# Nine of 22 pairs of up projections as two-by-two block products with seven products each

## The chip, the cores and the metric

The program runs on one core of a Trainium2 chip. The metric is the device time of one execution in microseconds (us); lower is better. The core has TensorE (PE in the profile: matmuls, with the loading of weights as PEld), VectorE (DVE), ScalarE (ACT), GpSimd (POOL) and SyncE (SP), which here issues DMAs. Each takes its instructions in order, and they wait for each other by semaphores.

## The reference

The reference is a transformer block, followed by a second part with an Hgrn mixer and a Fourier mixer, all in float32 on 512 tokens of width 1024. The change is in the block's two feed-forward layers:

```
h = modulate(x, norm_w, shift, scale)           # 512 x 1024
gu = einsum('bsd,df->bsf', h, w13)              # w13: 1024 x 5632
g, u = split(gu, 2)                             # each 512 x 2816
x = x + 0.5 * gate * einsum('bsf,fd->bsd', silu(g) * u, w2)
```

The shifts, scales and gates come from a product of one vector with w_ada (1024 x 9216), and from a second such matrix.

## The kernel before

Everything lies with channels on the partitions and tokens along the free axis: hH and hL hold the normalized input as 8 tiles of 128 channels x 512 tokens, split into a high part (fp32r) and a low part, the rest. A product is three matmuls, high x high, high x low and low x high (`products`, L328 to L330). A column tile of w13 is 128 outputs x 1024 inputs, a "slot" of 512 KB; the gate's tile and the up's tile of the same 128 outputs stand one after the other in the stream, and the two are a "pair". There are 22 pairs (44 slots) per feed-forward, then 24 slots of w2 for the down projections.

A slot comes by DMA on SyncE into raw (ring of three), ScalarE copies it to wh (`split_hi`, L319), and VectorE makes wl = raw - wh (`split_lo`, L324). `gemm` has TensorE sum 8 inputs x 3 matmuls of 128x128 by 512 tokens into one PSUM bank. After a pair ScalarE takes the Silu of the gate (L607), VectorE multiplies by the up (L652), ScalarE copies the result to sH (L610) and VectorE makes sL (L654). Three pairs use banks 0 to 5 in turn; the loops `with pe.Fori(1, 7)`, `act.Fori` and `dve.Fori` run over groups of three pairs.

Between these VectorE multiplies tiles of the modulation's matrix by the vector and sums them along the row (`ada_sum`, L760). GpSimd issues the DMAs of these tiles (`ada_load`, L746) into a ring of four; in the feed-forwards that is all it does. In the Hgrn stage (about 1050 to 1950 us) GpSimd and VectorE share elementwise work: L1912, L1906 and L1918 are VectorE's, L2099 and L2086 GpSimd's. In the Fourier stage after it, GpSimd scales weight slots (L2664) while VectorE has small sums (L2562).

The order of the work is written out by hand: each engine's function (`ffn_pe`, `ffn_act`, `ffn_dve`) issues its instructions in the order in which they run.

## Time and profile before

| | |
|---|---|
| median of three timed runs | 2259.44 us (2259.39 to 2260.4) |
| profiled execution | 2260.44 us, span 2258.8 us |
| TensorE busy | 2222.0 us (98%) |
| VectorE, ScalarE, GpSimd busy | 65%, 42%, 20% |
| first feed-forward, pair 3 to the last | about 69.7 to 275.7 us (multiplies at L652) |
| second feed-forward, pair 3 to the last | about 768.7 to 975.1 us |

The profile is of one execution. "Busy" counts the union of an engine's instructions, durations of matmuls overlap, and the distance of two starts is what one matmul costs in a row. A row of a timeline gives start, duration, engine, line, operation, output <- inputs and shape; in brackets is the idle time of the engine before it and what ended it.

### The profile page before, as it was taken

What the parts mean: (1) busy time and instruction counts of PE and PEld (TensorE: products, weight loads), DVE (VectorE), ACT (ScalarE), POOL (GpSimd) and SP (SyncE); (2) the same over time, 40 slices, a digit from 0 to 9 for tenths busy, and PEclk for the clock granted to TensorE, in tenths of its full rate; (3) what the DMA queues carried; (4) which work ended last, traced back from release to release, by engine and by line L of the source; (5) the groups of instructions that cost most, each with busy time, mean ns of one, the idle gap of its engine ahead of it and who ended that gap; (6) DMA issues with size and microseconds to landing.
All of it is one profiled execution on the core that took longest, in us unless ns stands there. A gap on an engine that the chain in (4) does not pass through costs nothing. (4 is left out here: it accounts for less than half of the span.)

```text
span 2258.8 us, 38427 instructions
## 1 busy us (share of the span) xinstructions
PE 2222.0 (98%) x14812; PEld 1845.2 (82%) x14812; DVE 1460.1 (65%) x2080; ACT 944.7 (42%) x1553; POOL 454.4 (20%) x546
## 2 busy tenths in 40 slices
PE   8999999999999999999999999999999999899998
PEld 5888888787788888888888888888888887788887
DVE  5666554766445766535557777676776778757767
ACT  4232322754433322223335554444445555542234
POOL 0111100120000111000034444333334344101102
PEclk9999999999999999999999999999999999999999
DMA  8776553221222666432211112111111121122222
GB/s 323 247 233 225 201 195 133 78 92 58 75 93 94 242 222 233 139 122 94 103 57 57 58 57 67 57 66 58 57 58 65 57 67 57 62 88 98 85 93 75
DMA packets 70639, 256.50 MB, mean 114 GB/s; under 512 B 7648, under 2 KB 7904, under 8 KB 70368
## 3 DMA queue, kind: packets, MB, share of 16 engines
q1 hardware_dynamic: 52048, 186.81, 24.2%
q0 software_dynamic: 18448, 67.66, 8.9%
q8 instruction: 106, 1.74, 0.3%
q14 instruction: 37, 0.30, 0.0%
HBM read 252.34 MB, written 2.10 MB: 113 GB/s over the span
## 5 line engine op out<-in xcount | busy, mean ns | idle before, releaser
L324 DVE TENSOR_TENSOR wl<-raw,wh 128x1024 fp32r<-128x1024 f32 x331 | 419.9, 1269 | 408.6 <-ACT wh L319 403.9
L328 PE MATMUL ps<-hH,wh 128*128 128x512 f32 x1640 | 650.7, 397 | 4.2 <-issue 2.4
L330 PE MATMUL ps<-hH,wl 128*128 128x512 f32 x1640 | 639.7, 390 | 0.0
L329 PE MATMUL ps<-hL,wh 128*128 128x512 f32 x1640 | 638.6, 389 | 0.0
L319 ACT ACTIVATE wh<-raw 128x1024 fp32r<-128x1024 f32 x331 | 348.0, 1052 | 209.5 <-PE ps L330 206.8
L328 PEld LDWEIGHTS ps<-hH,wh 128*128 128x128 f32 x1640 | 308.0, 188 | 70.3 <-issue 7.1
L330 PEld LDWEIGHTS ps<-hH,wl 128*128 128x128 f32 x1640 | 307.8, 188 | 65.9
L329 PEld LDWEIGHTS ps<-hL,wh 128*128 128x128 f32 x1640 | 308.2, 188 | 61.1 <-issue 0.7
L2099 POOL TENSOR_TENSOR XR<-XR,fp 128x512 f32<-128x512 f32 x112 | 148.5, 1326 | 290.6 <-ACT KQ L1777 236.3
L746 POOL DMA_DIRECT2D araw<-in_ada x120 | 63.4, 528 | 421.3 <-DVE araw L760 416.1
L760 DVE SCALAR_TENSOR_TENSOR araw<-araw,c_wide 128x1024 f32<-128x1024 f32 x120 | 140.8, 1220 | 0.0
L328 PE MATMUL ps<-sH,wh 128*128 128x512 f32 x352 | 137.1, 390 | 0.0
L329 PE MATMUL ps<-sL,wh 128*128 128x512 f32 x352 | 136.9, 389 | 0.0
L330 PE MATMUL ps<-sH,wl 128*128 128x512 f32 x352 | 136.9, 389 | 0.0
L1912 DVE TENSOR_TENSOR XL<-XL,fp 128x512 f32<-128x512 f32 x112 | 126.4, 1129 | 5.5 <-ACT KQ L1777 5.0
L610 ACT ACTIVATE sH<-nt 128x512 f32 (+1 forms) x42 | 26.6, 632 | 216.6 <-DVE nt L652 216.6
L328 PE MATMUL ps<-hcH,wh 128*128 128x256 f32 x384 | 111.7, 291 | 0.0
L1775 ACT ACTIVATE KQ<-XL 128x512 f32<-128x512 f32 x80 | 52.0, 650 | 142.2 <-DVE XL L1912 74.1
L329 PE MATMUL ps<-hcL,wh 128*128 128x256 f32 x384 | 108.6, 283 | 0.0
L330 PE MATMUL ps<-hcH,wl 128*128 128x256 f32 x384 | 108.5, 283 | 0.0
L1918 DVE COPY_PREDICATED scT<-mask,ps 128x512 f32<-128x512 uint8 x128 | 94.9, 741 | 12.7 <-PE ps L1530 9.1
L2086 POOL TENSOR_TENSOR XL<-XL,fp 128x128 f32<-128x128 f32 x128 | 100.0, 782 | 1.3
(425 smaller groups left out, 3661.5 us busy)
## 6 DMA issues: line engine op xcount, KB each, us to landing
raw<-in_ws SPq DMA_DIRECT2D x331, 512.0 KB, 3.5
araw<-in_ada POOLq DMA_DIRECT2D x120, 512.0 KB, 5.1
praw<-in_ada SPq DMA_DIRECT2D x8, 1024.0 KB, 16.2
xin<-in_x SPq DMA_DIRECT2D x2, 1024.0 KB, 6.4
c_wide<-in_crow POOLq DMA_DIRECT2D x3, 512.0 KB, 4.8
out_x<-xout SPq DMA_DIRECT2D x3, 512.0 KB, 2.6
...
```

What stands on the lines that cost most here:

```text
L319: act.activation(wh[:, j, :], raw[:, j, :], ACT.Copy).then_inc(hi_ready, 1)
L324: dve.tensor_tensor(wl[:, j, :], raw[:, j, :], wh[:, j, :].bitcast(F32), ALU.subtract).then_inc(lo_ready, 1)
L328: pe.matmul(o, a_hi, b_hi, start=start, stop=False, **kw)
L329: pe.matmul(o, a_hi, b_lo, start=False, stop=False, **kw)
L330: return pe.matmul(o, a_lo, b_hi, start=False, stop=stop, **kw)
L746: pool.dma_start(araw[:, k % ADA_RING, :], tiles[bass.ds(g, 1), k].rearrange("g p n -> (g p) n")).then_inc(ada_ld[k % ADA_RING], 16)
L760: dve.scalar_tensor_tensor(tile, tile, 1.0, c_wide[:, :], ALU.mult, ALU.mult, accum_out=red[:, k:k + 1]).then_inc(ada_step, 1)
L1775: act.activation(left, halves(XL[:, :, 0:T], lv)[0], ACT.Copy).then_inc(h_mg, 1)
L1912: dve.tensor_tensor(left, left, spread(blocks_of(l, 0, T, 1), lv), ALU.mult).then_inc(h_xl, 1)
L1918: dve.copy_predicated(scT[:, :].rearrange("p (c t) -> p c t", t=P), mask[:, j, :].unsqueeze(1).broadcast_to([P, 4, P]), ps[:, 6 + j % 2, : ...
L2086: pool.tensor_tensor(lef, lef, spread(blocks_of(l, T, TC, 1)[:, 0:1], lv), ALU.mult).then_inc(h_xc, 1)
L2099: pool.tensor_tensor(right, right, spread(blocks_of(l, 0, T, 0), lv), ALU.mult).then_inc(h_xr, 1)
```

## The change

In each feed-forward pairs 3 to 11 (SEVEN) are computed as a product of two-by-two blocks: gate and up are the two rows, the two halves of the 1024 inputs are the inner index, and the two halves of the 512 tokens are the columns. Instead of eight block products there are seven (Strassen's scheme in Winograd's form), each with 4 inputs x 3 matmuls of 256 tokens. They need four sums of weight blocks per pair (GpSimd, 512 elements each, into sums12 and sums34), four combinations of token blocks per feed-forward (comb_raw, combH and combL), and additions behind the products. Some of these are made by ScalarE copying a partial result from one PSUM region into another, to which the next product is added (r2 <- r1, r3 <- r2); the rest are two additions of 256 tokens on VectorE. The operands are called a (the gate's slot), b (sums12), c (sums34) and d (half of the up's slot). The low part of the pair's result (sL) moves from VectorE to GpSimd. In the stage VectorE takes two tiles of the modulation per pair; the rest moves to later pairs and, in the first feed-forward, to the down projections (A_LATE). SyncE reloads a raw slot when the sums and lows that read it are done.

On VectorE, before, this is one pair of the loop (L649 and the like compute the wait's value):

```order
L324 TENSOR_TENSOR wl<-raw,wh 128x1024
L323 REGISTER_ALU
L324 TENSOR_TENSOR wl<-raw,wh 128x1024
L760 SCALAR_TENSOR_TENSOR araw,red<-araw,c_wide 128x1024
L758 REGISTER_ALU
L760 SCALAR_TENSOR_TENSOR araw,red<-araw,c_wide 128x1024 x2
L649 REGISTER_ALU
L337 REGISTER_ALU
L652 TENSOR_TENSOR nt<-nt,ps 128x512
L654 ISA
L654 TENSOR_TENSOR sL<-nt,sH 128x512
```

After the change one pair of the nine reads so on VectorE (its own line numbers; L1067 is a tile of the modulation, the first two L693 are blocks c and d of this pair, the next two blocks a and b of the next one):

```order
L1067 SCALAR_TENSOR_TENSOR araw,red<-araw,c_wide 128x1024
L693 TENSOR_TENSOR wl<-sums,wh 128x1024
L693 TENSOR_TENSOR dL<-raw,dH 128x512
L1067 SCALAR_TENSOR_TENSOR araw,red<-araw,c_wide 128x1024
L693 TENSOR_TENSOR wl<-raw,wh 128x1024
L693 TENSOR_TENSOR wl<-sums,wh 128x1024
L746 TENSOR_TENSOR nt<-ps,rs 128x256
L748 TENSOR_TENSOR rs<-rs 128x256
L756 TENSOR_TENSOR nt<-nt,ps 128x256
L758 TENSOR_TENSOR nt<-nt,rs 128x256
```

There is one tile less and one and a half lows more, four operations of half length replace the multiply, and sL is gone. Ahead of the first of these pairs VectorE has this, from the low part of pair 0's result on:

```order
L953 TENSOR_TENSOR sL<-nt,sH 128x512
L338 TENSOR_TENSOR wl<-raw,wh 128x1024 x2
L610 TENSOR_TENSOR sums<-hH,hL 128x1024 x2
L951 TENSOR_TENSOR nt<-nt,ps 128x512
L953 TENSOR_TENSOR sL<-nt,sH 128x512
L693 TENSOR_TENSOR wl<-raw,wh 128x1024
L639 TENSOR_TENSOR combL<-comb_raw,combH 128x1024 x4
L962 TENSOR_TENSOR nt<-nt,ps 128x512
L693 TENSOR_TENSOR wl<-sums,wh 128x1024
```

L610 adds high and low parts of the tokens, L639 makes the lows of the combinations; the multiply of pair 2 (L962) and the low of block b stand behind them. On GpSimd, before, a feed-forward has only the loads of the modulation's tiles:

```order
L746 ISA
L746 DMA araw<-in_ada 128x1024
L745 REGISTER_ALU
L746 ISA
L746 DMA araw<-in_ada 128x1024
```

After it, the end of the combinations, the sums of pairs 3 and 4 and the low part of pair 3's result read:

```order
L627 TENSOR_TENSOR comb_raw<-sums,comb_raw 128x512
L652 TENSOR_TENSOR sums<-raw 128x512
L654 TENSOR_TENSOR sums<-sums,raw 128x512
L657 TENSOR_TENSOR sums<-raw 128x512
L659 TENSOR_TENSOR sums<-raw,sums 128x512
L652 TENSOR_TENSOR sums<-raw 128x512
L654 TENSOR_TENSOR sums<-sums,raw 128x512
L657 TENSOR_TENSOR sums<-raw 128x512
L659 TENSOR_TENSOR sums<-raw,sums 128x512
L769 DMA araw<-in_ada 128x1024 x2
L664 TENSOR_TENSOR sL<-nt,sH 128x512
```

Five operations of 512 elements per pair stand on GpSimd now, and the loads stand between them.

The diff, cut to its core:

```diff
-        LATE_SUMS = ((7, 0, 3), (7, 3, 6), (7, 6, 8), (8, 0, 2), (8, 2, 4), (8, 4, 6), (8, 6, 8))
+        SEVEN = range(3, 12)
+        N_SEVEN = len(SEVEN)
+        A_LATE = (4, 4, 0, 4, 4, 4, 4, 0)
...
+        LEFT, RIGHT = slice(0, TC), slice(TC, T)
+        r5_copy, r3_copy = rs[:, LEFT], rs[:, RIGHT]
...
+        def seven_banks(q):
+            return (ps[:, b, LEFT] for b in ((0, 1, 2, 3), (6, 7, 4, 5))[(q - SEVEN[0]) % 2])
+        def seven_pe(pe, i, s0, q):
+            r1, r5, r2, r3 = seven_banks(q)
+            def product(out, what, half, high, low, start=False):
+                for k in range(4):
+                    c = slice((4 * half + k) * P, (4 * half + k + 1) * P)
+                    a_hi, a_lo = (dH[:, c], dL[:, c]) if what == "d" else (wh[:, home(i, what), c], wl[:, home(i, what), c])
+                    pe.matmul(out, a_hi, high(k), start=start and k == 0, stop=False, skip_group_check=True)
+                    pe.matmul(out, a_hi, low(k), start=False, stop=False, skip_group_check=True)
+                    last = pe.matmul(out, a_lo, high(k), start=False, stop=k == 3, skip_group_check=True)
+                return last
...
+            pe.wait_ge(ffn_mul, KF * i + q + 2)
+            pe.wait_ge(w_lo, block_at(i, q, "a"))
+            product(r1, "a", 0, *tokens(0, LEFT), start=True).then_inc(w_prod, 1)
+            pe.wait_ge(w_lo, block_at(i, q, "b"))
+            product(r5, "b", 0, *comb(0), start=True).then_inc(w_prod, 1)
+            pe.wait_ge(w_copy, copy_at(i, q, 1))
+            product(r2, "b", 1, *comb(1)).then_inc(w_prod, 1)
+            product(r1, "a", 1, *tokens(4, LEFT)).then_inc(w_prod, 1)
+            pe.wait_ge(w_lo, block_at(i, q, "c"))
+            pe.wait_ge(w_copy, copy_at(i, q, 2))
+            product(r3, "c", 0, *comb(2)).then_inc(w_prod, 1)
+            product(r2, "c", 1, *tokens(4, RIGHT)).then_inc(w_prod, 1)
+            pe.wait_ge(w_lo, block_at(i, q, "d"))
+            pe.wait_ge(w_copy, copy_at(i, q, 4))
+            product(r3, "d", 0, *comb(3)).then_inc(slot_done, 2)
+        def comb_sums_dve(dve, i, m):
+            if m == 0:
+                dve.wait_ge(nl_done, 16 * i + 8)
+            else:
+                dve.wait_ge(w_sum, 16 + 53 * i + 4 * m)
...
+            op.then_inc(w_add, 1)
...
+        def combs_pool(pool, i):
+            h1, h2 = (t[:, :].rearrange("p (a t) -> p a t", a=2) for t in (sums12, sums34))
+            for m in range(2):
+                pool.wait_ge(w_add, 16 + 20 * i + m + 1)
+                n = 16 + 53 * i + 4 * m
+                pool.tensor_tensor(raw_comb(0, m), h1[:, :, RIGHT], h1[:, :, LEFT], ALU.subtract).then_inc(w_sum, 1)
+                pool.wait_ge(w_sum, n + 1)
+                pool.tensor_tensor(raw_comb(1, m), h2[:, :, RIGHT], raw_comb(0, m), ALU.subtract).then_inc(w_sum, 1)
+                pool.wait_ge(w_sum, n + 2)
+                pool.tensor_tensor(raw_comb(2, m), h2[:, :, RIGHT], h1[:, :, RIGHT], ALU.subtract).then_inc(w_sum, 1)
+                pool.tensor_tensor(raw_comb(3, m), h2[:, :, LEFT], raw_comb(1, m), ALU.subtract).then_inc(w_sum, 1)
...
+        def combs_dve(dve, i):
+            for n in range(4):
+                dve.wait_ge(w_hi, comb_at(i, n + 1))
+                dve.tensor_tensor(combL[:, n, :], comb_raw[:, n, :], combH[:, n, :].bitcast(F32), ALU.subtract).then_inc(w_lo, 1)
+        def weight_sums_pool(pool, i, s0, q):
+            s = s0 + 2 * q
+            g, u = raw[:, s % RING, :], raw[:, (s + 1) % RING, :]
+            n = sum_at(i, q, 0)
+            raw_loaded(pool, s)
+            raw_loaded(pool, s + 1)
+            if q > SEVEN[0]:
+                pool.wait_ge(w_lo, block_at(i, q - 1, "b"))
+            else:
+                pool.wait_ge(w_sum, 16 + 53 * i + 8)
+            pool.tensor_tensor(sums12[:, 0:T], u[:, 0:T], u[:, T:], ALU.add).then_inc(w_sum, 1)
+            pool.wait_ge(w_sum, n + 1)
+            pool.tensor_tensor(sums12[:, T:], sums12[:, 0:T], g[:, 0:T], ALU.subtract).then_inc(w_sum, 1)
+            if q > SEVEN[0]:
+                pool.wait_ge(w_lo, block_at(i, q - 1, "c"))
+            pool.tensor_tensor(sums34[:, 0:T], g[:, 0:T], u[:, 0:T], ALU.subtract).then_inc(w_sum, 1)
+            pool.wait_ge(w_sum, n + 2)
+            pool.tensor_tensor(sums34[:, T:], g[:, T:], sums12[:, T:], ALU.subtract).then_inc(w_sum, 1)
+        def low_of_pair_pool(pool, i, q):
+            pool.wait_ge(ffn_h, KF * i + q + 1)
+            pool.tensor_tensor(sL[:, q, :], s32, sH[:, q, :].bitcast(F32), ALU.subtract).then_inc(w_sum, 1)
...
+        def block_high_act(act, i, s0, q, what):
+            s = s0 + 2 * q
+            if what == "a":
+                raw_loaded(act, s)
+                act.wait_ge(slot_done, s0 + 3 + 1 + RING) if q == SEVEN[0] else act.wait_ge(w_prod, prod_at(i, q - 1, 4))
+            elif what == "b":
+                act.wait_ge(w_sum, sum_at(i, q, 2))
+                act.wait_ge(slot_done, s0 + 4 + 1 + RING) if q == SEVEN[0] else act.wait_ge(w_prod, prod_at(i, q - 1, 3))
+            elif what == "c":
+                act.wait_ge(w_sum, sum_at(i, q, 4))
+                act.wait_ge(slot_done, s0 + 5 + 1 + RING) if q == SEVEN[0] else act.wait_ge(w_prod, prod_at(i, q - 1, 6))
+            else:
+                raw_loaded(act, s + 1)
+                act.wait_ge(slot_done, s + RING)
+            dst = dH[:, :] if what == "d" else wh[:, home(i, what), :]
+            act.activation(dst, block_src(s0, q, what), ACT.Copy).then_inc(w_hi, 1)
+        def block_low_dve(dve, i, s0, q, what):
+            dve.wait_ge(w_hi, block_at(i, q, what))
+            hi, lo = (dH[:, :], dL[:, :]) if what == "d" else (wh[:, home(i, what), :], wl[:, home(i, what), :])
+            dve.tensor_tensor(lo, block_src(s0, q, what), hi.bitcast(F32), ALU.subtract).then_inc(w_lo, 1)
...
+        def seven_act(act, i, s0, q):
+            r1, r5, r2, r3 = seven_banks(q)
+            last = q == SEVEN[-1]
+            act.wait_ge(w_prod, prod_at(i, q, 1))
+            act.activation(r2, r1, ACT.Copy).then_inc(w_copy, 1)
+            block_high_act(act, i, s0, q, "c")
+            block_high_act(act, i, s0, q, "d")
+            act.wait_ge(w_prod, prod_at(i, q, 3))
+            act.activation(r3, r2, ACT.Copy).then_inc(w_copy, 1)
+            act.activation(r5_copy, r5, ACT.Copy).then_inc(w_copy, 1)
+            if last:
+                act.sem_inc(hi_ready, 2 * N_SEVEN)
+                for u in range(2):
+                    after_seven_act(act, i, s0, u)
+            else:
+                block_high_act(act, i, s0, q + 1, "a")
+                block_high_act(act, i, s0, q + 1, "b")
+            act.wait_ge(w_prod, prod_at(i, q, 5))
+            act.activation(r3_copy, r3, ACT.Copy).then_inc(w_copy, 1)
+            act.wait_ge(ffn_mul, KF * i + q + 3)
+            act.activation(sil[:, LEFT], r1, ACT.Silu).then_inc(w_copy, 1)
+            act.wait_ge(w_add, add_at(i, q, 1))
+            act.activation(sil[:, RIGHT], sil[:, RIGHT], ACT.Silu).then_inc(sil_done, 1)
+            act.wait_ge(ffn_mul, KF * i + q + 4)
+            act.activation(sH[:, q, :], s32, ACT.Copy).then_inc(ffn_h, 1)
+        def seven_dve(dve, i, s0, q, n):
+            r1, r5, r2, r3 = seven_banks(q)
+            ada_tiles(dve, i, n, n + 1)
+            block_low_dve(dve, i, s0, q, "c")
+            block_low_dve(dve, i, s0, q, "d")
+            ada_tiles(dve, i, n + 1, n + 2)
+            if q == SEVEN[-1]:
+                dve.sem_inc(lo_ready, 2 * N_SEVEN)
+                for u in range(2):
+                    split_lo(dve, s0 + 2 * q + 2 + u)
+            else:
+                block_low_dve(dve, i, s0, q + 1, "a")
+                block_low_dve(dve, i, s0, q + 1, "b")
+            dve.wait_ge(ffn_mul, KF * i + q + 3)
+            dve.wait_ge(w_prod, prod_at(i, q, 6))
+            dve.wait_ge(w_copy, copy_at(i, q, 3))
+            dve.tensor_tensor(sil[:, RIGHT], r2, r5_copy, ALU.add).then_inc(w_add, 1)
+            dve.wait_ge(w_copy, copy_at(i, q, 4))
+            dve.tensor_tensor(r3_copy, r3_copy, r5_copy, ALU.add).then_inc(w_add, 1)
+            if q == SEVEN[0]:
+                dve.wait_ge(ffn_l, KF * i + q + 1)
+            else:
+                dve.wait_ge(w_sum, low_at(i, q - 1))
+                dve.sem_inc(ffn_l, 1)
+            dve.wait_ge(sil_done, KF * i + q + 1)
+            wait_slot(dve, s0 + 2 * q + 1)
+            dve.tensor_tensor(s32[:, LEFT], sil[:, LEFT], r3, ALU.mult)
+            dve.wait_ge(w_add, add_at(i, q, 2))
+            dve.tensor_tensor(s32[:, RIGHT], sil[:, RIGHT], r3_copy, ALU.mult).then_inc(ffn_mul, 1)
...
+        def seven_pool(pool, i, s0):
+            ada_loads(pool, i, 0, ADA_RING)
+            combs_pool(pool, i)
+            weight_sums_pool(pool, i, s0, SEVEN[0])
+            for q in SEVEN:
+                if q < SEVEN[-1]:
+                    weight_sums_pool(pool, i, s0, q + 1)
+                n = ADA_RING + 2 * (q - SEVEN[0])
+                ada_loads(pool, i, n, n + 2)
+                low_of_pair_pool(pool, i, q)
+            ada_loads(pool, i, ADA_RING + 2 * N_SEVEN, (56, 48)[i])
...
-            for p in range(3):
+            for p in range(2):
                 pair(p, 0, s0 + 2 * p)
-            with act.Fori(1, 7) as g:
+            block_high_act(act, i, s0, SEVEN[0], "a")
+            combs_act(act, i)
+            wait_slot(act, s0 + 4)
+            act.wait_ge(ffn_mul, KF * i + 5)
+            act.activation(sil, ps[:, 4, :], ACT.Silu).then_inc(sil_done, 1)
+            block_high_act(act, i, s0, SEVEN[0], "b")
+            act.wait_ge(ffn_mul, KF * i + 6)
+            act.activation(sH[:, 2, :], s32, ACT.Copy).then_inc(ffn_h, 1)
+            for q in SEVEN:
+                seven_act(act, i, s0, q)
+            with act.Fori(4, 7) as g:
...
-            if i == 0:
-                c_silu_act(act, 1)
-            act.preload_act_table_set(EXP_LN)
+            if i == 1:
+                act.preload_act_table_set(EXP_LN)
             for o in range(KD):
                 for w in range(W2S):
                     split_hi(act, s0 + 44 + 3 * o + w + LEAD)
+                if i == 0 and o == 2:
+                    c_silu_act(act, 1)
+                    act.preload_act_table_set(EXP_LN)
...
-            def three(g):
-                for p in range(3):
-                    pair(p, g, s0 + 2 * p, at(p, g, 3), lambda: ada_sum(dve, i, g, 3 * p, min(3 * p + 3, KD)))
-
-            three(0)
-            with dve.Fori(1, (7, 6)[i]) as g:
-                three(g)
-            for p in range(3) if i else ():
-                pair(p, 6, s0 + 2 * p, at(p, 6, 3))
+            pair(0, 0, s0, 0, lambda: comb_sums_dve(dve, i, 0))
+            pair(1, 0, s0 + 2, 1, lambda: comb_sums_dve(dve, i, 1))
+            block_low_dve(dve, i, s0, SEVEN[0], "a")
+            combs_dve(dve, i)
+            dve.wait_ge(sil_done, KF * i + 3)
+            wait_slot(dve, s0 + 5)
+            dve.wait_ge(ffn_l, KF * i + 3)
+            dve.tensor_tensor(s32, sil, ps[:, 5, :], ALU.mult).then_inc(ffn_mul, 1)
+            block_low_dve(dve, i, s0, SEVEN[0], "b")
+            dve.wait_ge(ffn_h, KF * i + 3)
+            dve.tensor_tensor(sL[:, 2, :], s32, sH[:, 2, :].bitcast(F32), ALU.subtract).then_inc(ffn_l, 1)
+            n = 0
+            for q in SEVEN:
+                seven_dve(dve, i, s0, q, n)
+                n += 2
+            dve.wait_ge(w_sum, low_at(i, SEVEN[-1]))
+            dve.sem_inc(ffn_l, 1)
+            for q in range(SEVEN[-1] + 1, KF):
+                ada_tiles(dve, i, n, n + 3)
+                n += 3
+                if q < KF - 1:
+                    pair(q % 3, 0, s0 + 2 * q, q)
...
-                    if o < KD - 1:
-                        ada_sum(dve, 0, *LATE_SUMS[o])
+                    ada_tiles(dve, 0, n, n + A_LATE[o])
+                    n += A_LATE[o]
...
+            def seven_slot(i, s0, n):
+                q, u = divmod(n - RING - s0, 2)
+                if u:
+                    sp.wait_ge(w_lo, block_at(i, q, "d"))
+                else:
+                    sp.wait_ge(w_sum, sum_at(i, q, 4))
+                    sp.wait_ge(w_lo, block_at(i, q, "a"))
+                sp.dma_start(raw[:, n % RING, :], ws[n]).then_inc(loaded[n % RING], 16)
...
+            seven_pool(pool, 0, S_FFN1)
...
+            seven_pool(pool, 1, S_FFN2)
```

## Rows read from the trace of the kernel before

**Rows 1.** The page: span; busy time, share of the span and instructions of each engine.

```profile
span 2258.8 us, 38427 instructions
...
PE 2222.0 (98%) x14812; PEld 1845.2 (82%) x14812; DVE 1460.1 (65%) x2080; ACT 944.7 (42%) x1553; POOL 454.4 (20%) x546
```

**Rows 2.** Busy time by stretch: length, PE, PEld, DVE, ACT, POOL, granted clock, DMA.

```profile
121.76:132.64 10.88, 10.88 (x50) 9.01 (x49) 7.18 (x13) 3.12 (x4) 1.58 (x3) 1.00 0.73 241
```

**Rows 3.** Instructions in order, TensorE, first feed-forward: start, duration, engine, line, shape.

```profile
199.92 0.39 PE L328 MATMUL ps<-hH,wh 128*128 128x512 f32 x1
...
209.22 0.39 PE L330 MATMUL ps<-hH,wl 128*128 128x512 f32 x1
```

**Rows 4.** Instructions in order, TensorE, Hgrn stage.

```profile
1149.92 0.28 PE L329 MATMUL ps<-hcL,wh 128*128 128x256 f32 x1
...
1152.19 0.28 PE L330 MATMUL ps<-hcH,wl 128*128 128x256 f32 x1
```

**Rows 5.** Instructions in order, VectorE, one pair, second feed-forward.

```profile
818.90 1.23 DVE L324 TENSOR_TENSOR wl<-raw,wh 128x1024 fp32r<-128x1024 f32 x1 [2.55 <-ACT wh L319]
...
820.05 1.22 DVE L760 SCALAR_TENSOR_TENSOR araw<-araw,c_wide 128x1024 f32<-128x1024 f32 x1
...
823.48 0.68 DVE L652 TENSOR_TENSOR nt<-nt,ps 128x512 f32<-128x512 f32 x1
```

**Rows 6.** Groups of ScalarE by form: count, busy us, mean ns, idle before.

```profile
L319 ACT ACTIVATE wh<-raw 128x1024 fp32r<-128x1024 f32 x331 | 348.0, 1052 | 209.5 <-PE ps L330 206.8 <-PEq L866 1.3 <-PE ps L364 1.2
...
L1732 ACT ACTIVATE sg_f<-ps 128x256 f32<-128x256 f32 x32 | 12.5, 390 | 0.0
```

**Rows 7.** Groups of VectorE by form.

```profile
L2552 DVE TENSOR_TENSOR ds<-ps,qs 128x257 f32<-128x257 f32 x8 | 3.4, 420 | 0.0
```

**Rows 8.** Instructions in order, GpSimd, Hgrn and Fourier stages.

```profile
1145.84 1.31 POOL L2099 TENSOR_TENSOR XR<-XR,fp 128x512 f32<-128x512 f32 x1 [4.81 <-ACT KQ L1777]
...
1152.41 1.65 POOL L2099 TENSOR_TENSOR XR<-XR,fp 128x512 f32<-128x512 f32 x1 [4.42 <-ACT nt L1777]
...
1158.65 1.56 POOL L2099 TENSOR_TENSOR XR<-XR,fp 128x512 f32<-128x512 f32 x1 [0.74 <-ACT KQ L1777]
...
2140.76 2.40 POOL L2664 TENSOR_TENSOR raw<-raw,nt 128x1024 f32<-128x1024 f32 x1 [29.18 <-DMA raw<-in_ws]
```

**Rows 9.** Instructions in order, VectorE, the same stretches.

```profile
1152.35 0.69 DVE L1912 TENSOR_TENSOR XL<-XL,fp 128x512 f32<-128x512 f32 x1 [0.49 <-ACT nt L1777]
1152.96 0.68 DVE L1948 TENSOR_TENSOR zs<-ps,zs 128x512 f32<-128x512 f32 x1
...
1158.59 0.69 DVE L1912 TENSOR_TENSOR XL<-XL,fp 128x512 f32<-128x512 f32 x1 [0.61 <-ACT KQ L1777]
1159.47 1.83 DVE L324 TENSOR_TENSOR wl<-raw,wh 128x1024 fp32r<-128x1024 f32 x1 [0.19 <-ACT wh L319]
...
2140.99 2.32 DVE L2562 TENSOR_TENSOR fy<-ds,fz_first 128x129 f32<-128x129 f32 x1
```

**Rows 10.** One line's instructions: count, duration ns min/median/max, first and last start.

```profile
L2562 DVE TENSOR_TENSOR fy<-ds,fz_first x12: 295/296/2377, 2033.0 to 2209.9; 128x129 f32<-128x129 f32 x12
```

**Rows 11.** Instructions in order, VectorE, first feed-forward, pairs 1 and 2.

```profile
57.73 1.23 DVE L324 TENSOR_TENSOR wl<-raw,wh 128x1024 fp32r<-128x1024 f32 x1 [0.20 <-ACT wh L319]
...
58.88 1.22 DVE L760 SCALAR_TENSOR_TENSOR araw<-araw,c_wide 128x1024 f32<-128x1024 f32 x1
...
69.73 0.69 DVE L652 TENSOR_TENSOR nt<-nt,ps 128x512 f32<-128x512 f32 x1
```

**Rows 12.** Busy time by stretch, end of the Hgrn stage.

```profile
1942.20:1945.60 3.40, 3.40 (x9) 2.62 (x10) 2.62 (x3) 0.69 (x2) 0.00 (x0) 0.50 0.25 67
```

**Rows 13.** Instructions in order, TensorE, the same stretch.

```profile
1942.09 0.69 PE L328 MATMUL ps<-y0H,wh 128*128 128x512 f32 x1 [2.27 <-DVE y0L L1944]
1942.58 0.63 PE L329 MATMUL ps<-y0L,wh 128*128 128x512 f32 x1
1943.00 0.63 PE L330 MATMUL ps<-y0H,wl 128*128 128x512 f32 x1
```

More of the change, by code:

```diff
@@ L235, in build @@
             osqL = sb("osqL", [P, T], F32R, ph)
+        with ExitStack() as ph:
+            dL = sb("dL", [P, T], F32R, ph)
+            dH = sb("dH", [P, T], F32R, ph)
         sq = sb("sq", [P, T])
@@ L305, in build @@
         s_out = sem("s_out")
+        w_sum, w_hi, w_lo, w_prod, w_copy, w_add = s_praw[:6]
         def at(s, g=0, per=0):
@@ new lines, in low_at, with block_at, comb_at, prod_at @@
+        def low_at(i, q):
+            m = q - SEVEN[0]
+            return 16 + 53 * i + 12 + 5 * m + (5 if q < SEVEN[-1] else 1)
+        def block_at(i, q, what):
+            m, n = q - SEVEN[0], "abcd".index(what)
+            first = (1, 6, 7, 8)[n] if m == 0 else 6 + 4 * m + (-1, 0, 1, 2)[n]
+            return 16 + 40 * i + first
+        def comb_at(i, n):
+            return 16 + 40 * i + 1 + n
+        def prod_at(i, q, n):
+            return 16 + 54 * i + 6 * (q - SEVEN[0]) + n
+        def copy_at(i, q, n):
+            return 16 + 45 * i + 5 * (q - SEVEN[0]) + n
@@ L568, in ffn_pe @@
                     ffn_pair_pe(pe, i, s0, p, 0)
-            with pe.Fori(1, 7) as g:
+            for q in SEVEN:
+                seven_pe(pe, i, s0, q)
+            for p in range(3):
+                if p == 0:
+                    pe.wait_ge(w_copy, copy_at(i, SEVEN[-1], 5))
+                elif p == 1:
+                    pe.wait_ge(ffn_mul, KF * i + SEVEN[-1] + 4)
+                ffn_pair_pe(pe, i, s0, p, 4)
+            with pe.Fori(5, 7) as g:
                 for p in range(3):
```

91 lines of the change are left out of this document (75 added, 16 removed).

## Prediction

> **What bounds the kernel now.** I read the page first, then the busy time by stretch, then single instructions in order of time. The page gives a span of 2258.8 us with TensorE busy for 98% of it [rows 1]. In the up projections of a feed-forward nothing else comes near: in a stretch as long as one pair (10.88 us) TensorE is busy throughout, VectorE 7.18, ScalarE 3.12 and GpSimd 1.58 us, at full clock [rows 2]. So a pair costs what its matmuls cost, one after the other without a gap.
>
> What one costs is not its duration. The page's 389 ns is the time from entry to end, and matmuls overlap; the reader should look at starts. From 199.92 to 209.22 there are 41 steps between matmuls of 512 columns: 0.2268 us each, and 48 of them make 10.89 us, the pair [rows 3]. Matmuls of 256 columns stand in the Hgrn stage: from 1149.92 to 1152.19 there are 19 steps, 0.1195 us each [rows 4]. Their duration of 0.28 against 0.39 us would have given a wrong price.
>
> **TensorE's part of the change.** A pair goes from 2 products of 24 matmuls of 512 columns to 7 products of 12 of 256 columns: 84 x 0.1195 = 10.04 us against 10.88. It saves 0.84 us a pair, 15.1 us over 18 pairs, if nothing makes TensorE wait. The two groups show no step between starts that is longer at the end of a product, so I take semaphores that are already there at nothing.
>
> **ScalarE's part.** Per pair three highs of 1024, one of 512, the high of the result, and six pieces of 256. With 1.052 us for 1024 elements and 0.390 for 256 [rows 6], and 0.61 between them for 512, it is 3.2 + 1.2 + 2.3 = 6.7 us of at least 10.04. It is not the bound, but it sits in the chain below.
>
> **VectorE's part.** From one operation to the next it takes 1.15 us for a low part of 1024 (818.90 to 820.05) and 1.14 for a tile of the modulation (three from 820.05 to 823.48) [rows 5]. The duration is about 0.09 longer than that step, so 512 elements (0.68) count 0.60 and 256 (0.42, [rows 7]) count 0.33. Before, a pair has two lows, 8/3 tiles, a multiply and a low of the result: 6.5 us. Now it has three lows of 1024 and two tiles (5 x 1.145 = 5.73), one low of 512 (0.60) and four pieces of 256 (1.32): 7.65 us. Alone that hides under 10.04.
>
> **GpSimd's part, which decides.** In the first and second feed-forward GpSimd has only issued DMAs so far. Now a pair gives it five operations of 512 elements, four sums of weights and the low part of the result, which leaves VectorE. One takes 1.31 us when nothing disturbs it (1145.84) [rows 8]: 6.6 us, under 10.04 as well. But the two engines stop each other. At 2140.76 GpSimd begins an operation of 2.40 us, and VectorE's, begun at 2140.99, lasts until 2143.31, 2.32 us [rows 8, 9]; the median of its form is 0.296 [rows 10]. The other way round, GpSimd's of 1158.65 needs 1.56 us, because VectorE's ran until 1159.28; it ends 0.93 after that, and VectorE's low begun at 1159.47 then needs 1.83 instead of 1.23 [rows 5, 8, 9]. GpSimd's of 1152.41 ends 1.02 us after the VectorE operation in front, 1152.35 + 0.69; and where one of VectorE's inputs is in PSUM there is no loss, 0.68 us at 1152.96 beside that same GpSimd operation [rows 8, 9].
>
> The Trainium skill says the same as a rule (page "SBUF — State Buffer", section "Who interferes with whom"): a VectorE instruction with two inputs in SBUF contends with a GpSimd instruction that reads SBUF, and the one issued second blocks until the first is done. The three collisions above agree with it (2.32 us against 0.296). By that rule the modulation's tiles, which also have two inputs in SBUF, take part, which no row here shows; the sum with them is the forecast, the sum without is the second rival.
>
> So a GpSimd operation stands in front of a VectorE operation and costs it the part that needs both, 0.93 to 1.02 us; I take 1.0. Eight of VectorE's ten operations per pair read two tiles in SBUF (the sum from PSUM and the left multiply don't), so there is nearly always one to be stopped, and GpSimd's five fall among them in turn: 7.65 + 5 x 1.0 = 12.65 us a pair. What VectorE waits besides, for ScalarE's second Silu, is about what it gains where its two PSUM operations run beside GpSimd. TensorE meets this at two places. Its third product needs ScalarE's copy of the first, and ScalarE gives that only after the high part of the previous pair's result, which waits for VectorE's two multiplies, which stand behind the lows of the next pair's first two blocks. And the seventh needs a copy that stands behind the next pair's second high, which waits for GpSimd's sums. Neither can slip over many pairs, so the pair takes VectorE's 12.65. Bounds: 10.04, if GpSimd costs VectorE nothing, and 14.2, if every GpSimd operation stops it for the whole 1.31. The sums are made for the next pair, so eight pairs of nine have them; the ninth I take at 10.9.
>
> **The entry.** Before the first such pair the four combinations of tokens must be there. VectorE's sums for the second half follow the low of slot 5 (57.73, next start 58.88 [rows 11]): 58.9 + 2 x 1.15 = 61.2. GpSimd makes four operations of them, 5.1 us, plus 1.3 behind two of VectorE's: 67.6. Then its four weight sums and VectorE's four lows of combinations take turns: 4 x (1.0 + 1.15) = 8.6, to 76.2; the multiply of pair 2 and the low of block b follow, to 78.0. TensorE is free of pair 2 at 69.6 (its multiply starts at 69.73 [rows 11]) and done with the first product at 71.0. It pauses 7.0 us. After a pause of 2.27 us at the end of the Hgrn stage the granted clock went to 0.50, that is 1.2 GHz, for 3.4 us [rows 12, 13], with starts 0.42 apart: 1.7 us lost. I take 7.0 + 1.7 = 8.7 per feed-forward. Without stops between the engines the pause would be about 2; upper end 10.5.
>
> **The rest.** The weight slots' loads keep their size, and one is asked for more than half a pair before its use. Eight tiles of the modulation move from the first feed-forward's pairs into its down projections, together with a Silu and its table; there TensorE has 66 matmuls, 15.0 us, per output tile, and VectorE with four tiles under 10 us: nothing. If that cover failed it would cost a few us at most.
>
> **The sum.** Per feed-forward 8 x 12.65 + 10.9 + 8.7 - 9 x 10.88 = 101.2 + 19.6 - 97.9 = +22.9; for both +45.8. The profiled execution took 2260.4 us (its span and 1.6 around it), 1.0 above the median of the timed runs. 2259.4 + 45.8 = 2305 us.
>
> **Rivals.**
> - GpSimd is free (faster). Then the pair takes 10.04, the entry pauses 2: 2 x (9 x 10.04 + 2 - 97.9) = -11, 2248 us. For it: the engine loads fit singly. Against it: the collisions, in every place where such operations meet. It decides from a pair time below about 10.6. Chance 0.07, and 0.03 for the way to it, within 0.2% of before.
> - The tiles of the modulation don't collide. Then one GpSimd operation a pair, or two, runs beside them: 11.6 a pair, 2 x (8 x 11.6 + 19.6 - 97.9) = +29, 2288 us. For it: no row shows that form in a collision. Against it: its inputs lie like those of the forms that do. Chance 0.20.
> - The clock falls in each pair. TensorE pauses 12.65 - 10.04 = 2.6 us a pair; if it pauses in one piece, as where the clock fell [rows 12, 13], 1.7 us are lost on the chain in 16 pairs: +27 more, 2332 us. Against it: the pause should come in two pieces or three. Chance 0.12.
> - The forecast: 0.58, with its own range 2292 to 2322.
>
> The range for all: the upper end is the pair time of 14.2 with an entry of 10.5, 2 x (8 x 14.2 + 10.9 + 10.5 - 97.9) = +74, 2334; the lower end, 2280, leaves out the first rival and a little of the second. What a measurement can tell from no change is 0.2%, 4.5 us. Faster 0.07, same 0.03, slower 0.90.
>
> **What would show it.** Starts of 256-column matmuls 0.12 apart within a product; 12 to 13 us from pair to pair, in it VectorE busy almost throughout, with its lows and tiles at 1.8 to 2.3 us instead of 1.23; TensorE waiting before the third and the seventh product for ScalarE; a pause of 5 to 9 us at the entry behind the low of block b with a granted clock of 0.50 after it. I am wrong if the lows keep 1.23 us beside GpSimd, or if the pair takes 10 to 11 us.

## The result: slower by 2.6%

The changed kernel takes 2317.24 us (median of 4 runs, 2317.14 to 2317.64) against 2259.51 before (4 runs, 2259.39 to 2260.40): a ratio of 1.0255, 95% interval 1.0237 to 1.0273. The forecast was 2305 us.

First the page of the changed kernel, beside [rows 1].

```profile
span 2315.8 us, 39371 instructions
...
PE 2226.9 (96%) x15460; PEld 1872.1 (81%) x15460; DVE 1594.1 (69%) x2168; ACT 1007.3 (43%) x1687; POOL 657.5 (28%) x652
```

The span grew by 57.0 us, TensorE's busy time by 4.9: the time is TensorE waiting, and the page's shares hardly show it (96% busy, 98% before). A stretch as long as one pair shows it, against [rows 2]; the columns are length, PE, PEld, DVE, ACT, POOL, granted clock, DMA.

```profile
133.70:147.04 13.34, 11.06 (x86) 10.30 (x86) 12.38 (x14) 6.15 (x11) 10.88 (x7) 1.00 0.46 157
```

A pair takes 13.34 us where it took 10.88, and the engine that is busy almost throughout is VectorE now (12.38), not TensorE. The instructions in order say why. VectorE in this pair, in order of start (start, duration, engine, line, form, in brackets the idle time ahead of it and what ended it):

```profile
134.03 1.22 DVE L1067 SCALAR_TENSOR_TENSOR araw<-araw,c_wide 128x1024 f32<-128x1024 f32 x1
...
136.06 1.43 DVE L693 TENSOR_TENSOR wl<-sums,wh 128x1024 fp32r<-128x1024 f32 x1 [0.80 <-ACT wh L687]
137.42 1.77 DVE L693 TENSOR_TENSOR dL<-raw,dH 128x512 fp32r<-128x512 f32 x1
139.12 2.31 DVE L1067 SCALAR_TENSOR_TENSOR araw<-araw,c_wide 128x1024 f32<-128x1024 f32 x1
...
141.36 2.28 DVE L693 TENSOR_TENSOR wl<-raw,wh 128x1024 fp32r<-128x1024 f32 x1
143.57 2.31 DVE L693 TENSOR_TENSOR wl<-sums,wh 128x1024 fp32r<-128x1024 f32 x1
```

GpSimd in the same pair:

```profile
134.87 1.55 POOL L664 TENSOR_TENSOR sL<-nt,sH 128x512 fp32r<-128x512 f32 x1 [2.36 <-ACT sH L727]
136.39 2.26 POOL L652 TENSOR_TENSOR sums<-raw 128x512 f32<-128x512 f32 x1
138.72 1.62 POOL L654 TENSOR_TENSOR sums<-sums,raw 128x512 f32<-128x512 f32 x1
140.31 2.25 POOL L657 TENSOR_TENSOR sums<-raw 128x512 f32<-128x512 f32 x1
142.53 2.27 POOL L659 TENSOR_TENSOR sums<-raw,sums 128x512 f32<-128x512 f32 x1
```

Read the two lists by their ends. VectorE's second tile begins at 139.12 and ends at 141.43; GpSimd's sum in front of it ends at 140.34, and the tile needs 1.09 us from there. GpSimd's next sum is listed from 140.31 and ends at 142.56, 1.13 after that tile; the low part listed from 141.36 ends 1.08 after that sum; and so on. The two engines take turns, one operation at a time. Undisturbed, a tile or low part is 1.22 or 1.23 [rows 5] and a GpSimd operation 1.31 [rows 8].

TensorE waits in four pieces. These are its instructions of the pair that had idle time ahead of them:

```profile
135.11 0.39 PE L572 MATMUL ps<-combH,wh 128*128 128x256 f32 x1 [0.82 <-ACT ps L707]
141.86 0.36 PE L572 MATMUL ps<-combH,dH 128*128 128x256 f32 x1 [0.73 <-ACT rs L721]
143.79 0.36 PE L572 MATMUL ps<-hH,wh 128*128 128x256 f32 x1 [0.26 <-DVE wl L693]
145.93 0.39 PE L572 MATMUL ps<-combH,wh 128*128 128x256 f32 x1 [0.47 <-DVE wl L693]
```

The first two are the third and the seventh product, waiting for ScalarE's copies as predicted; the other two wait for low parts. ScalarE is late for the two copies in the way forecast. It makes the one for the third product right behind the high part of the previous pair's result, which waited for VectorE's multiply, and the one for the seventh right behind the next pair's second high part, which waited for GpSimd's sum:

```profile
134.15 0.63 ACT L727 ACTIVATE sH<-nt 128x512 fp32r<-128x512 f32 x1 [0.82 <-DVE nt L758]
...
140.38 1.06 ACT L687 ACTIVATE wh<-sums 128x1024 fp32r<-128x1024 f32 x1 [0.97 <-POOL sums L654]
```

At the entry, TensorE's first product of the second block:

```profile
81.21 0.58 PE L572 MATMUL ps<-combH,wh 128*128 128x256 f32 x1 [10.59 <-DVE wl L693]
```

From the start in front of it this is 10.87 us; in the second feed-forward 9.9. The work that this product waits for is late from its start. These are VectorE's sums for the second half of the combinations, GpSimd's last combination and VectorE's four low parts of them:

```profile
61.30 2.36 DVE L610 TENSOR_TENSOR sums<-hH,hL 128x1024 f32<-128x1024 f32 x2 [1.18 <-POOL comb_raw L627]
68.99 1.29 POOL L627 TENSOR_TENSOR comb_raw<-sums,comb_raw 128x512 f32<-128x512 f32 x1
71.41 8.02 DVE L639 TENSOR_TENSOR combL<-comb_raw,combH 128x1024 fp32r<-128x1024 f32 x4 [3.52 <-ACT combH L633]
```

And the stretches of this pause and after it, columns as above:

```profile
70.40:81.10 10.70, 0.22 (x2) 0.01 (x1) 9.69 (x7) 6.29 (x9) 7.82 (x4) 0.72 0.15 44
81.10:85.30 4.20, 4.09 (x19) 4.09 (x20) 4.20 (x6) 1.36 (x2) 3.17 (x2) 0.50 0.05 18
```

The clock is at half for 4.2 us after it, as it was behind the pause of [rows 12, 13].

Where the 57 us are can be read from the multiplies that end the pairs (VectorE, right half): the first, the second, the eighth and the ninth of the first feed-forward.

```profile
93.64 0.42 DVE L758 TENSOR_TENSOR nt<-nt,rs 128x256 f32<-128x256 f32 x1
106.96 0.42 DVE L758 TENSOR_TENSOR nt<-nt,rs 128x256 f32<-128x256 f32 x1
...
187.11 0.42 DVE L758 TENSOR_TENSOR nt<-nt,rs 128x256 f32<-128x256 f32 x1
196.41 0.42 DVE L758 TENSOR_TENSOR nt<-nt,rs 128x256 f32<-128x256 f32 x1
```

Before, pair 2's multiply stood at 69.73 [rows 11]. Counted from there, the entry with the first pair took 23.9 us, seven pairs 93.5 (13.35 each), the last 9.3: 126.7 us for what took 97.9. That is 28.8 in the first feed-forward; the down projections begin 29.2 us later in the first (275.40 before, 304.63 now) and 57.3 in the second (974.89, 1032.16). Behind that nothing moved by more than 0.3 us. For the second feed-forward, pair 2's multiply before and the first pair's now:

```profile
768.68 0.69 DVE L652 TENSOR_TENSOR nt<-nt,ps 128x512 f32<-128x512 f32 x1
821.18 0.42 DVE L758 TENSOR_TENSOR nt<-nt,rs 128x256 f32<-128x256 f32 x1
```

### The profile page after: what moved, and what is told of

Its sections match the earlier page's. It is cut to its first block and busy times, and to the rows that moved or that the text cites. A ratio compares the mean times of both kernels' runs of the same rounds, so it can differ in the third digit from the quotient of the medians.

```text
span 2315.8 us, 39371 instructions
## 1 busy us (share of the span) xinstructions
PE 2226.9 (96%) x15460; PEld 1872.1 (81%) x15460; DVE 1594.1 (69%) x2168; ACT 1007.3 (43%) x1687; POOL 657.5 (28%) x652
## 5 line engine op out<-in xcount | busy, mean ns | idle before, releaser
L338 DVE TENSOR_TENSOR wl<-raw,wh 128x1024 fp32r<-128x1024 f32 x295 | 378.6, 1287 | 283.6 <-ACT wh L333 282.7
L342 PE MATMUL ps<-hH,wh 128*128 128x512 f32 x1352 | 538.7, 398 | 3.7 <-issue 1.9
L344 PE MATMUL ps<-hH,wl 128*128 128x512 f32 x1352 | 527.7, 390 | 0.0
L343 PE MATMUL ps<-hL,wh 128*128 128x512 f32 x1352 | 526.5, 389 | 0.0
L333 ACT ACTIVATE wh<-raw 128x1024 fp32r<-128x1024 f32 x291 | 306.5, 1054 | 200.4 <-PE ps L344 197.4
L342 PEld LDWEIGHTS ps<-hH,wh 128*128 128x128 f32 x1352 | 253.9, 188 | 58.6 <-issue 6.6
L344 PEld LDWEIGHTS ps<-hH,wl 128*128 128x128 f32 x1352 | 253.7, 188 | 54.5
L343 PEld LDWEIGHTS ps<-hL,wh 128*128 128x128 f32 x1352 | 254.1, 188 | 50.1 <-issue 0.7
L1067 DVE SCALAR_TENSOR_TENSOR araw<-araw,c_wide 128x1024 f32<-128x1024 f32 x120 | 159.8, 1365 | 4.9 <-POOL sL L664 4.5
L572 PE MATMUL ps<-combH,wh 128*128 128x256 f32 x216 | 66.1, 306 | 39.0 <-DVE wl L693 26.8
```

The lines of the kernel that those rows point to most:

```text
L333: act.activation(wh[:, j, :], raw[:, j, :], ACT.Copy).then_inc(hi_ready, 1)
L338: dve.tensor_tensor(wl[:, j, :], raw[:, j, :], wh[:, j, :].bitcast(F32), ALU.subtract).then_inc(lo_ready, 1)
L342: pe.matmul(o, a_hi, b_hi, start=start, stop=False, **kw)
L343: pe.matmul(o, a_hi, b_lo, start=False, stop=False, **kw)
L344: return pe.matmul(o, a_lo, b_hi, start=False, stop=stop, **kw)
L572: pe.matmul(out, a_hi, high(k), start=start and k == 0, stop=False, skip_group_check=True)
```

## Experiments

Two theories stood at the start. By the first, GpSimd's operations that read SBUF hold up VectorE's with two inputs there, tiles included, and VectorE's sum sets the pair. By the rival, TensorE's waits come from the chain of copies and semaphores, and would stay without GpSimd.

**e1: the sums cut short.** All four block sums of a pair take 8 columns in place of 512, with all waits and the order kept, for example:

```diff
-            pool.tensor_tensor(sums12[:, 0:T], u[:, 0:T], u[:, T:], ALU.add).then_inc(w_sum, 1)
+            pool.tensor_tensor(sums12[:, 0:8], u[:, 0:8], u[:, T:T + 8], ALU.add).then_inc(w_sum, 1)
```

> The changed kernel with GpSimd's four sums of weights per pair cut from 512 elements to 8 (the sums of the other elements are left out, so blocks b and c hold stale numbers); all waits, the order and everything else stay. Theory (each GpSimd operation that reads SBUF stops one VectorE operation with two inputs in SBUF for about 1.08 us, and VectorE's turn sets the pair): VectorE needs 7.65 us plus about 1 of waits, less than TensorE's 10.04, so the pair falls from 13.33 to 10.0 to 10.6 us, VectorE's lows are back at 1.23 us, the pause at the entry shrinks from 10.9 to about 5, and the whole to about 2258 us (2250 to 2268). Rival (the ring of ScalarE's copies between PSUM regions, semaphores and TensorE's third and seventh product is that long by itself): the pair stays above 12 us and the whole above 2295.

Measured, in a single run: 2263.1 us, before 2260.12 on the same chip. The argument rests on the pair in the trace:

```profile
130.00:140.07 10.07, 10.07 (x86) 10.07 (x85) 8.08 (x13) 6.07 (x12) 4.25 (x7) 1.00 0.65 207
```

The pair is 10.07 us, TensorE busy throughout: the seven products with all their copies and waits cost what the step of [rows 4] says, 10.04. The chain theory falls. Yet the kernel isn't faster than before. The 15 us that 18 pairs save are lost again in the entries: 14 of them in pauses of 7.5 and 6.5 us, where the eight combinations of tokens are still GpSimd's. The rest of the loss, some 3.6 us, is put down to the half clock after them, which the trace shows (0.50 from 77.7 to 82.0) and no run tests. In the entry the four low parts of the combinations took 4.6 us beside the short sums, where they took 8.0 in the changed kernel:

```profile
71.35 4.63 DVE L639 TENSOR_TENSOR combL<-comb_raw,combH 128x1024 fp32r<-128x1024 f32 x4 [3.53 <-ACT combH L633]
```

They began as late as in the changed kernel, at 71.35.

**e2: GpSimd writes and doesn't read.** Each sum becomes a memset of its 512 columns.

```diff
-            pool.tensor_tensor(sums12[:, 0:T], u[:, 0:T], u[:, T:], ALU.add).then_inc(w_sum, 1)
+            pool.memset(sums12[:, 0:T], 0.0).then_inc(w_sum, 1)
```

> The changed kernel with the four sums of weights per pair replaced by four memsets of the same 512 elements on GpSimd, which write SBUF and read nothing (the sums are left out). If only a GpSimd operation that reads SBUF stops VectorE: lows at 1.23 us beside them, the pair at 10.0 to 10.6 us, the whole about 2258. If any GpSimd operation on SBUF stops it: lows longer by the length of a memset, the pair at 7.65 + 1 + 4 memsets, 11 us or more.

Measured, in a single run: 2263.69 us, pair 10.07. GpSimd's first three, and VectorE's tile beside them:

```profile
132.66 0.53 POOL L652 MEMSET sums<- 128x512 f32 x1 [1.74 <-issue]
133.24 0.53 POOL L654 MEMSET sums<- 128x512 f32 x1
133.71 0.53 POOL L657 MEMSET sums<- 128x512 f32 x1
```

```profile
132.52 1.21 DVE L1067 SCALAR_TENSOR_TENSOR araw<-araw,c_wide 128x1024 f32<-128x1024 f32 x1
```

The tile keeps 1.21 us, though all three memsets began while it ran, where it took 2.31 beside sums that read. The other order shows the same: in the next pair a low part of 512 elements begins while a memset runs and keeps its 0.68 us.

```profile
141.89 0.53 POOL L654 MEMSET sums<- 128x512 f32 x1
141.99 0.68 DVE L693 TENSOR_TENSOR dL<-raw,dH 128x512 fp32r<-128x512 f32 x1
```

The semaphores are those of the changed kernel, so it is GpSimd's reading that stops VectorE. The Trainium skill ("SBUF — State Buffer", section "Who interferes with whom") makes this difference too; the trace agrees, 1.21 against 2.31.

**e3: no tiles in the nine pairs.** The modulation's tiles go to the ten pairs behind, five each, and the rest to the down projections.

```diff
-            ada_tiles(dve, i, n, n + 1)
...
-            ada_tiles(dve, i, n + 1, n + 2)
...
-                ada_tiles(dve, i, n, n + 3)
-                n += 3
+                m1_ = min(n + 5, (50, 48)[i])
+                ada_tiles(dve, i, n, m1_)
+                n = m1_
```

> The changed kernel with the modulation's two tiles per pair taken out of the nine pairs: five per pair in pairs 12 to 21 instead, the rest in the down projections. Same result. Theory: VectorE loses 2 x 1.14 us of its own per pair, the four sums still stop four of its lows: 13.33 - 2.3 = 11.0 us a pair (10.7 to 11.5), the entry stays, pairs 12 to 21 stay at 10.88; 8 x 2.3 x 2 = 37 us less, 2280 us (2274 to 2292). Rival (ring of copies and semaphores): the tiles are not in the ring, the pair stays at 13.0 to 13.4 and the time at 2317.

Measured: 2307.47 us, ratio 1.0205 (1.0188 to 1.0222), 15 us above the top of the range expected. Its first half held: the pair fell to 11.43, by 1.9 for two tiles (2.3 expected). The second half didn't. In the pairs behind:

```profile
200.00:222.00 22.00, 20.69 (x90) 16.52 (x89) 17.20 (x26) 5.30 (x7) 4.70 (x9) 1.00 0.93 322
```

```profile
214.48 1.23 DVE L1063 SCALAR_TENSOR_TENSOR araw<-araw,c_wide 128x1024 f32<-128x1024 f32 x1 [1.44 <-DMA araw<-in_ada]
```

With five tiles a pair the DMA engines are busy 93% and move 322 GB/s. The fifth tile comes late, and as VectorE works in order, the low parts behind it are late for TensorE, which is busy 20.69 of 22 us there. In the first feed-forward the nine pairs end 13.9 us earlier than in the changed kernel (182.49, there 196.41), the down projections begin only 4.3 earlier (300.33, 304.63): the ten pairs give 9.6 us back. The tiles had been spread for the loads' sake too.

**e4: the block sums on VectorE.** The product's low part stays on GpSimd.

```diff
             block_low_dve(dve, i, s0, q, "d")
+            if q < SEVEN[-1]:
+                weight_sums_pool(dve, i, s0, q + 1)
```

> The changed kernel with the four sums of weights per pair moved from GpSimd to VectorE, between the low of block d and the low of block a; GpSimd keeps the combinations at the entry and the low part of the result. Same result. Theory: per sum VectorE pays 0.60 us of its own instead of 1.08 of standing still: 13.33 - 4 x 0.48 = 11.4 us a pair (11.0 to 11.8), lows at 1.23 us, the entry shorter by 1 to 3 us, the whole 2285 us (2276 to 2294). Rival (GpSimd's sums run beside VectorE for the most part and the ring sets the pair): 2.4 us more work on the engine in the ring, 13.3 us or more, 2317 or slower.

Measured: 2286.16 us, ratio 1.0116 (1.0099 to 1.0133); pair 11.5, pauses 9.0 and 8.1. Four sums cost VectorE 0.60 to 0.72 us each from start to start as its own work, and 1.06 to 1.09 each as GpSimd's. Handing work to the idle engine cost more than doing it. One line shows what else is in the pair:

```profile
138.44 1.43 DVE L693 TENSOR_TENSOR wl<-sums,wh 128x1024 fp32r<-128x1024 f32 x1 [0.80 <-ACT wh L687]
```

The 0.80 us in front of the third block's low part stay: VectorE waits there for ScalarE, which makes the result's high part, a copy and then this block's high part in a row.

**e5: TensorE kept busy through the pause.**

```diff
+            if q == SEVEN[0]:
+                for _ in range(42):
+                    pe.matmul(ps[:, 6, :], wh[:, home(i, "a"), 0:P], hH[:, 0, :], start=True, stop=True, skip_group_check=True)
             pe.wait_ge(w_lo, block_at(i, q, "b"))
```

> The changed kernel, with 42 extra TensorE products of 512 columns (about 9.5 us of them, into a bank that nothing reads) ahead of the second product of the first of the nine pairs in each feed-forward, so that TensorE is busy in the pause there. Theory: the pause is VectorE's and GpSimd's chain and stays as long for the real products; the granted clock stays at 1.00 through it, but the pairs behind it are bound by VectorE at 13.3 us, so the clock bought little: 0 to 2 us per feed-forward, time 2313 to 2318. Rival, that the half clock after the pause is a loss of its own (10.2 us at half clock, about 4 of them with products): 4 us or more per feed-forward come back, time 2309 or less.

Measured: 2316.88 us, ratio 1.0250 (1.0234 to 1.0265). The stretch behind the pause, as shown above for the changed kernel:

```profile
81.10:85.30 4.20, 4.20 (x36) 4.20 (x37) 4.20 (x5) 1.75 (x4) 3.36 (x2) 1.00 0.01 4
```

At full clock TensorE does 36 matmuls in place of 19, and the time is the same within what can be told. The first pair is no shorter either: from pair 2's multiply to its own VectorE takes 14.32 us (79.08 to 93.40), and 14.29 in the changed kernel (79.35 to 93.64). The half clock was real and cost nothing here, since VectorE was what the pair waited for.

**e6: the entry's combinations on VectorE,** begun earlier and with their high parts in another order; sums, tiles and low parts as in the changed kernel.

```diff
-                pool.tensor_tensor(raw_comb(0, m), h1[:, :, RIGHT], h1[:, :, LEFT], ALU.subtract).then_inc(w_sum, 1)
+            dve.tensor_tensor(raw_comb(n, m), x, y, ALU.subtract).then_inc(w_sum, 1)
 ...
-            combs_act(act, i)
+            combs_act(act, i, (0, 1))
+            block_high_act(act, i, s0, SEVEN[0], "b")
+            combs_act(act, i, (2, 3))
```

> The changed kernel, with the work ahead of the nine pairs in another order and place: VectorE itself makes the eight combinations of the normalized tokens (GpSimd made them), the first half's sums of high and low part begin as soon as the last low part is written (they stood behind a weight split), and the second block's high part stands between the combinations' high parts. Block sums of the weights, tiles and low parts stay as they were. Theory: the pause of 10.9 and 9.9 us is the alternation of GpSimd's and VectorE's work; 16 GpSimd operations less in the two entries leave VectorE about 25 us of work in 23 us, plus four block sums of the first pair on GpSimd that still hold it up by 1.08 us each: pause 4 to 6 us, pairs unchanged at 13.3 us, time 2303 to 2309. Rival, that the pause is TensorE's own wait for ScalarE's high parts: it stays at 9 to 11 us and the time at 2315 to 2319.

Measured: 2307.08 us, ratio 1.0207 (1.0191 to 1.0223), pair 13.33. TensorE's pauses in the first entry:

```profile
70.70 0.38 PE L572 MATMUL ps<-combH,wh 128*128 128x256 f32 x1 [1.10 <-DVE wl L691]
75.59 0.58 PE L572 MATMUL ps<-combH,wh 128*128 128x256 f32 x1 [3.20 <-ACT ps L705]
```

4.3 us in two pieces where it was 10.6. What is left has two causes. One is the first pair's four block sums, still on GpSimd (2.11 to 2.28 us each) against the low parts of the combinations. The other is order: the longer piece waits for a copy by ScalarE, which stands behind the high part of pair 2's result, and VectorE multiplies for that behind all four low parts. In e7, without the sums on GpSimd, the two pieces are 0.30 and 2.10 us.

**e7: everything on VectorE.** Sums, combinations and the product's low part go there; one tile per pair in the nine, four in the ten behind, in view of e3.

```diff
-            ada_tiles(dve, i, n, n + 1)
+            if q > SEVEN[0]:
+                ada_tiles(dve, i, n, n + 1)
+                low_of_pair_dve(dve, i, q - 1)
             block_low_dve(dve, i, s0, q, "c")
             block_low_dve(dve, i, s0, q, "d")
-            ada_tiles(dve, i, n + 1, n + 2)
+            if q < SEVEN[-1]:
+                weight_sums_dve(dve, i, s0, q + 1)
```

> The whole of the block sums, combinations and low parts of the products on VectorE, GpSimd with nothing but the issue of loads; one tile of the modulation per pair in the nine pairs and four in each of the ten pairs behind them (it was two and three). Theory, from the pair's terms: VectorE 5.4 us of low parts, multiplications and additions, 2.5 of block sums, 0.6 of the product's low part, 1.2 of one tile, 9.8 us in all, under TensorE's 10.04, so the pairs are bound by TensorE at 10.05 to 10.3 us; pause in the entry 1 to 3 us; the ten pairs behind stay at 10.9 (3.0 MB per pair are 275 GB/s, under the 320 to 330 at which five tiles per pair were held up); time 2249 (2244 to 2256), faster than the kernel before. Rival, that VectorE stays the bound through waits on ScalarE in its order (0.95 us per pair in the changed kernel): pairs at 10.8, time 2262 to 2266. Second rival, that four tiles per pair are held up by loads as five were: 0.3 us on each of 20 pairs, time 2254 to 2258.

Measured: 2254.53 us against 2259.96, ratio 0.9976 (0.9967 to 0.9985): faster than the kernel before, by 0.24%. The pair is 10.21, the ten pairs behind keep 10.88. The entry kept a pause of 2.38 us from start to start:

```profile
73.31 0.39 PE L567 MATMUL ps<-combH,wh 128*128 128x256 f32 x1 [2.10 <-ACT ps L695]
```

ScalarE's copy stood there behind a high part whose multiplication VectorE did after two low parts that could wait.

**e8: that multiplication earlier.**

```diff
-            combs_dve(dve, i, (2, 3))
             dve.wait_ge(sil_done, KF * i + 3)
 ...
             dve.tensor_tensor(s32, sil, ps[:, 5, :], ALU.mult).then_inc(ffn_mul, 1)
+            combs_dve(dve, i, (2, 3))
```

> As the kernel with everything on VectorE, with one step of its entry earlier: VectorE multiplies the pair ahead of the nine (0.68 us) before the low parts of the last two combinations (2.3 us), not after. In the kernel with everything on VectorE TensorE stood 2.38 us from start to start there, because ScalarE's copy for the third product stood behind the high part of that pair's product, which waited for this multiplication. Theory: this pause shrinks to under 0.6 us and the 1.0 us at the first pair's last product goes too, in both feed-forwards: time 2250 to 2252 against 2254.5. Rival, that the low parts of the combinations are late in their turn (the fifth product wants the third): 1 to 2 us of it come back as a wait there, time 2252.5 to 2255.

Measured: 2251.72 us against 2259.68, ratio 0.9966 (0.9952 to 0.9979). The pause at the third product is gone. The one at the seventh, 0.74 us in e7, grew to 1.40, where the expectation had it gone too:

```profile
69.86 0.39 PE L567 MATMUL ps<-combH,wh 128*128 128x256 f32 x1 [0.34 <-DVE wl L681]
78.99 0.36 PE L567 MATMUL ps<-combH,dH 128*128 128x256 f32 x1 [1.40 <-ACT rs L709]
```

One pair of it:

```profile
112.80:123.00 10.20, 10.20 (x86) 10.12 (x85) 9.77 (x17) 6.03 (x11) 0.53 (x1) 1.00 0.55 155
```

**e9: two sums of the next pair before the third block's low part,** to fill VectorE's last wait of 0.20 us.

```diff
                 low_of_pair_dve(dve, i, q - 1)
+                if q < SEVEN[-1]:
+                    weight_sums_dve(dve, i, s0, q + 1, (0,))
             block_low_dve(dve, i, s0, q, "c")
...
-                weight_sums_dve(dve, i, s0, q + 1)
+                weight_sums_dve(dve, i, s0, q + 1, (1,) if q > SEVEN[0] else (0, 1))
```

> As the kernel with the earlier multiplication, and in each of the nine pairs the first two block sums of the next pair (1.3 us) before the low part of this pair's third block, where VectorE waited 0.20 us for ScalarE, in place of behind it. Theory: VectorE is the bound of these pairs at 10.21 us (9.77 busy, 0.4 of waits), the wait goes and the pair falls to 10.05 to 10.10, TensorE's own length: 18 x 0.13 = 2.3 us, time 2248 to 2250. Rival, that the next pair's second weight tile has not landed by then (its buffer comes free 4.5 us before): VectorE waits for it and the pair grows to 10.3 to 10.8, time 2253 to 2262.

Measured: 2251.40 us, ratio 0.9964 (0.9950 to 0.9977), no different from e8. Most pairs fell to 9.9 to 10.1 us, but in the first feed-forward two took 10.56 and 10.83. In the longer one:

```profile
94.42 0.69 DVE L646 TENSOR_TENSOR sums<-raw 128x512 f32<-128x512 f32 x1 [0.82 <-issue]
```

VectorE stands 0.82 us before the first sum. The trace names no releaser, but it has the load of the second weight tile, issued at 89.16:

```profile
89.16 0.33 SPq L3008 DMA_DIRECT2D raw<-in_ws x1
DMA to landing us min/median/max: 5.2/5.2/5.2
```

It landed 5.18 us after its issue, at 94.34, and the sum began at 94.42. In the other long pair it is the same: issued at 119.91, landed at 124.84, the sum began at 124.92 after 0.56 us of waiting. The second tiles of the two pairs between landed 3.6 and 3.9 us after their issue. So the rival was right about the mechanism, in two pairs of the first feed-forward; why these two loads took longer is open.

## Why the prediction was right

The direction, the engine and the way were right, and the size was 12 us short. Step by step:

- **TensorE's part** held: 10.07 us a pair in e1 and e2 against 10.04 from [rows 4], and semaphores cost nothing.
- **The collision** held, tiles included, so the rival with a free GpSimd and the rival whose tiles don't collide fell: a tile takes 2.31 us in the changed kernel. The rival that the clock falls in each pair fell too: the clock stays at 1.00 in the pairs, where the waits come in four pieces.
- **The pair** was mis-sized: 13.34 for 12.65, outside the 12 to 13 given as a sign. Taken from the durations, GpSimd's four sums held VectorE up by 1.09, 1.09, 1.06 and 1.09 us (1.77 - 0.68, 2.31 - 1.22, 2.28 - 1.22, 2.31 - 1.22), each more than the 1.0 assumed, and its fifth operation only by 0.20, as VectorE was waiting for ScalarE for part of that time: 4.5 us where the sum has 5.0. The step that failed is the one behind it, "What VectorE waits besides ... is about what it gains where its two PSUM operations run beside GpSimd". VectorE waits 13.34 - 7.65 - 4.5 = 1.2 us. Only 0.16 of that is the wait for ScalarE's second Silu that the sentence names; 0.80 is the third block's high part, also in e4, which the forecast left out. Seven pairs in two feed-forwards: 2 x 7 x (13.35 - 12.65) = +9.8 us.
- **The entry with the first pair** was 23.9 for 21.35 (12.65 + 8.7), in the second feed-forward 23.3 (821.18 less 768.68, pair 2's multiply before, less the 29.2 of the first): +4.5 in both. TensorE stood idle for 10.6 and 9.6 us, not 7.0, and outside the 5 to 9 given as a sign. The low parts of the combinations took turns with GpSimd's sums about as priced, 7.9 us for 8.6 (71.41 to 79.35). What failed is the step before: they were to begin at 67.6 and began at 71.41. VectorE's sums for the second half began at 61.30, not 58.9: GpSimd's first four combinations held up the low parts ahead of them, and for the last 1.18 us VectorE waited for these combinations to end. GpSimd's last four ended at 70.28, not 67.6, and ScalarE's first high part, 1.1 us, which the forecast left out, stands between. The half clock, priced at 1.7, cost nothing (e5), and this error the other way hides about half of the longer pause.
- **The last pair,** without sums for a next one, took 9.3 for 10.9: -3.2 in both.
- **The rest** held: loads, down projections and everything behind them moved by nothing that shows.

The three together are 9.8 + 4.5 - 3.2 = 11.1; the span grew by 57.0 where 45.8 were forecast, 11.2 more. That the time came so near the forecast is in part luck: the half clock and the last pair were priced too high, the pair and the pause too low.
